# Hybrid decoder layer on eight cores: row-wise sums of squares for the last 14 tiles, and another order of the first and the attention loads

## What was changed

For tiles 18 to 31 the sum of squares is no longer a Gram product on TensorE. A second copy of x with tokens on partitions, `xs`, is given to the kernel in float32; a row tile of it (128x1024) is loaded on SyncE's queue two tiles ahead, and one ScalarE activation squares it and sums along the row, one tile ahead. The row buffers lie in places that are free then: three in the slabs of K and Q for tiles 18 and 19, and one, for tiles 20 to 31, where the masks of the attention lie later; the masks therefore come in one load, asked for at tile 31.

The first x loads no longer wait for one another; tiles 4 to 11 come in loads of two tiles instead of four, those of 8 to 11 earlier; the loads of weight chunk 3 come later and wait for tile 11. The first head's V is read back in two parts (tiles 0 to 27, asked for at tile 29, and the rest at the end); the second head's V waits for the late masks, and `w_out` waits for it and is asked for twelve attention units later. The loads of the residual x (`load_h`) and of the cross-attention's weights are placed otherwise between the heads. The DMA model of `order()` has two queues that share the bandwidth in place of one.

```diff
@@ order()
-        SEM, DMA_LAT, BW = 0.12, 2.2, 210e3
+        SEM, DMA_LAT, BW, SHARE = 0.12, 2.0, 240e3, {"pool": 90e3, "hw": 190e3}
...
-                bus = max(bus, free[e]) + o.nbytes / BW
-                o.end = bus + DMA_LAT
+                q, other = ("pool", "hw") if e == "pool" else ("hw", "pool")
+                t0 = max(bus[q], free[e] + (3.5 if e == "pool" else 0.0))
+                beside = max(0.0, bus[other] - t0)
+                if beside * SHARE[q] >= o.nbytes:
+                    bus[q] = t0 + o.nbytes / SHARE[q]
+                else:
+                    bus[q] = t0 + beside + (o.nbytes - beside * SHARE[q]) / BW
+                o.end = bus[q] + DMA_LAT
@@ first loads
-        load_x(2, 1, r=[("x", 0)])
-        load_x(3, 1, r=[("x", 1)])
+        load_x(2, 1)
+        load_x(3, 1)
         load_w(1, 0, r=[("ws", 0)])
         load_w(1, 1, r=[("ws", 1)])
-        load_x(4, 4, r=[("x", 2)])
+        load_x(4, 2)
+        load_x(6, 2)
@@ sums of squares
+        ROW0 = 18
+        rowb = [view(SLAB[i + 1] + 16 * KB, 1024, F32) for i in range(3)] + [view(202 * KB + 512, 1024, F32)]
+        def row_i(T):
+            return T % 3 if T < 20 else 3
+        def load_row(T):
+            DMA("sp", rowb[row_i(T)], xs_d[T], (), [("xrow", row_i(T))])
         def gunit(T):
-            for kc in range(8):
-                MM(psb[7][:, 0:128], xs(T, kc), xs(T, kc), kc == 0, kc == 7, [("x", T)], [("ps", 7)])
             i = T % 8
-            STT(junkD, psb[7][:, 0:128], 1.0 / D, ident, ALU.mult, ALU.mult, [("ps", 7), "ident"], [("s0", i)], acc=st(S0, i))
+            if T < ROW0:
+                for kc in range(8):
+                    MM(psb[7][:, 0:128], xs(T, kc), xs(T, kc), kc == 0, kc == 7, [("x", T)], [("ps", 7)])
+                STT(junkD, psb[7][:, 0:128], 1.0 / D, ident, ALU.mult, ALU.mult, [("ps", 7), "ident"], [("s0", i)], acc=st(S0, i))
+            else:
+                j = row_i(T)
+                ACT(rowb[j], rowb[j], AF.Square, [("xrow", j)], [("xrow", j), ("s0", i)], scale=float(D) ** -0.5, acc=st(S0, i))
@@ what is asked for at which unit
-                ("k", 4): [lambda: load_x(8, 4)], ("k", 6): [lambda: load_x(12, 4)], ("k", 9): [lambda: load_x(16, 4)],
-                ("k", 5): [lambda: load_w(3, 0)], ("k", 7): [lambda: load_w(3, 1)],
+                ("v", 1): [lambda: load_x(8, 2)], ("v", 3): [lambda: load_x(10, 2)], ("k", 6): [lambda: load_x(12, 4)], ("k", 9): [lambda: load_x(16, 4)],
+                ("k", 8): [lambda: load_w(3, 0, r=[("x", 11)]), lambda: load_w(3, 1, r=[("x", 11)])],
...
-                ("v", 20): [lambda: load_x(24, 4), lambda: WLOAD(mk16, mask_d[:, 0:256], ["mk16"]),
-                            lambda: WLOAD(mk4, mask_d[:, 256:1280], ["mk4"]),
-                            lambda: WLOAD(mk1_0, mask_d[:, 1280:2304], [("mk1", 0)])],
-                ("v", 24): [lambda: load_x(28, 4)]}
+                ("v", 20): [lambda: load_x(24, 4)],
+                ("v", 31): [lambda: WLOAD(view(202 * KB + 512, 2304, BF16), mask_d[:, 0:2304], ["mk16", "mk4", ("mk1", 0)] + over([("xrow", 3)]))],
+                ("v", 24): [lambda: load_x(28, 4)], ("v", 29): [lambda: load_v(0, 0)]}
...
             if T not in seen:
                 seen.add(T)
-                gunit(T)
+                if T < ROW0:
+                    gunit(T)
+                if T + 1 >= ROW0 and T + 1 < 32:
+                    gunit(T + 1)
+                if T + 2 >= ROW0 and T + 2 < 32:
+                    load_row(T + 2)
@@ attention
-        load_v(0)
+        load_v(0, 1)
         def late_loads():
             WLOAD(view(142 * KB, 3072, BF16), mask_d[:, 2304:5376], [("mk1", i) for i in (1, 2, 3)] + [("~", k) for k in wkeys([4, 5])])
-            load_v(1)
+            load_v(1, r=[("mk1", 1)])
+        def wout_loads():
             for i in range(2):
-                WLOAD(wout[:, i * 4096:(i + 1) * 4096], w_out_d[:, i * 4096:(i + 1) * 4096], [("wout", i)] + [("~", k) for k in stage1_small])
+                WLOAD(wout[:, i * 4096:(i + 1) * 4096], w_out_d[:, i * 4096:(i + 1) * 4096], [("wout", i)] + over(stage1_small),
+                      r=[("v16", 1)])
...
                 if v == 1:
                     late_loads()
+                if v == 13:
+                    wout_loads()
                 if r4 == 3 and g == 0:
                     if h + 2 < 4:
                         load_v(h + 2)
-                    if h != 2:
-                        load_h(h)
                     if h == 1:
+                        load_h(0)
+                    if h == 2:
                         DMA("sp", memf, mem_d, (), ["memf"] + over(slabkeys(1)))
-                    if h == 2:
                         for i in range(2):
                             WLOAD(wckv[:, i * 4096:(i + 1) * 4096], w_ckv_d[:, i * 4096:(i + 1) * 4096],
                                   [("wckv", i)] + over(vkeys(0)))
+                        load_h(1)
                     if h == 3:
                         WLOAD(wcq, w_cq_d, ["wcq"] + over(slabkeys(3)))
+                        load_h(3)
                         WLOAD(wco, w_co_d, ["wco"] + over(slabkeys(3)))
```

More of the change, by code:

```diff
@@ L104, in order @@
     def order(self):
-        SEM, DMA_LAT, BW = 0.12, 2.2, 210e3
+        SEM, DMA_LAT, BW, SHARE = 0.12, 2.0, 240e3, {"pool": 90e3, "hw": 190e3}
         avail = {e: [] for e in self.ENGS}
         free = {e: 0.0 for e in self.ENGS}
-        bus = 0.0
+        bus = {"pool": 0.0, "hw": 0.0}
         placed = [False] * len(self.ops)
@@ L252, in build_program @@
     xt_d = dt("xt", [32, 128, 1024], F32)
+    xs_d = dt("xs", [32, 128, 1024], F32)
     xr_d = dt("xr", [4, 128, 4096], F32)
@@ L309, in TR, with ACT @@
             P.op("pe", lambda e: e.transpose(out=out, in_=in_, identity=ident), r, w, 0.057)
-        def ACT(out, in_, func, r, w, bias=None, scale=None):
-            kw = {}
+        def ACT(out, in_, func, r, w, bias=None, scale=None, acc=None):
+            kw = {} if acc is None else {"accum_out": acc}
             if bias is not None:
@@ L585, in evac @@
                         CP("act" if j == 0 else "dve", o, i_, [("ps", b)],
-                           [("QT", h, g, jt) for h in range(4)] + ([("~", k) for k in [("ws", i) for i in range(4)] + [("vst", i) for i in range(4, 8)]] if jt < 4 else []))
+                           [("QT", h, g, jt) for h in range(4)] + ([("~", k) for k in [("ws", i) for i in range(4)] + [("vst", i) for i in range(4, 8)] + [("xrow", i) for i in range(3)]] if jt < 4 else []))
             at(slot + 1, lnexp)
@@ new lines, in build_program @@
+                ("v", 24): [lambda: load_x(28, 4)], ("v", 29): [lambda: load_v(0, 0)]}
+        VB = [164 * KB, 124 * KB]
+        wkeys = lambda cs: [("w", c, kc) for c in cs for kc in range(8)]
+        vb_old = [[("x", T) for T in range(20, 28)], wkeys([2, 3, 4])]
+        v16 = [view(VB[i], 4096, BF16) for i in range(2)]
+        v4 = [view(VB[i] + 8 * KB, 2560, BF16) for i in range(2)]
+        v1 = [view(VB[i] + 13 * KB, 17 * 128, BF16) for i in range(2)]
+        attnT = view(108 * KB, 4 * 2048, BF16)
@@ new lines, in build_program @@
+        mk1 = [mk1_0] + [view(142 * KB + i * 2 * KB, 1024, BF16) for i in range(3)]
+        Pt = [view(156 * KB + i * 2 * KB, 1024, BF16) for i in range(4)]
+        rdt = [view(154 * KB, 512, F32), view(Z + 16 * KB, 512, F32)]
+        wout = view(Z, 8192, BF16)
+        stage1_small = [("qs", i, j, h) for i in range(3) for j in range(2) for h in range(4)] + [("rt1", i) for i in range(2)] + [("rt2", i) for i in range(2)] + \
+                       [("vst", i) for i in range(4)] + [("ust", i) for i in range(3)]
@@ new lines, in load_v @@
+        def load_v(h, part=None, r=()):
+            i = h % 2
+            old = over(vb_old[i]) if h < 2 else []
+            vd = v_dram[h]
+            dep = {0: range(28), 1: range(28, 32), None: range(32)}[part]
+            allv = [("vd", T) for T in dep] + list(r)
+            o16 = v16[i].rearrange("p (a c) -> p a c", a=2)
+            s16 = vd.rearrange("(a p r) d -> p a (r d)", a=2, r=16)
+            o4, s4 = v4[i].rearrange("p (a c) -> p a c", a=5), vd[1536:4096].rearrange("(a p r) d -> p a (r d)", a=5, r=4)
+            o1, s1 = v1[i].rearrange("p (a c) -> p a c", a=17), vd[1920:4096].rearrange("(a p) d -> p a d", a=17)
+            if part is None:
+                DMA("sp", o16, s16, allv, [("v16", i)] + old)
+                DMA("sp", o4, s4, allv, [("v4", i)] + old)
+                DMA("sp", o1, s1, allv, [("v1", i)] + old)
+            elif part == 0:
+                DMA("sp", o16[:, 0:1, :], s16[:, 0:1, :], allv, [("v16a", i)] + old)
+                DMA("sp", o16[0:96, 1:2, :], s16[0:96, 1:2, :], allv, [("v16b", i)] + old)
+                DMA("sp", o4[:, 0:4, :], s4[:, 0:4, :], allv, [("v4a", i)] + old)
+                DMA("sp", o1[:, 0:13, :], s1[:, 0:13, :], allv, [("v1a", i)] + old)
+            else:
```

(5 more changed lines are left out.)

## The computation

```python
def rms_norm(x, g):
    xf = x.astype(jnp.float32)
    y = xf * lax.rsqrt(jnp.mean(xf * xf, axis=-1, keepdims=True) + EPS)
    return (y * g.astype(jnp.float32)).astype(x.dtype)

# per layer
proj = rms_norm(h, mix_norm_g) @ w_in      # 1024 -> 3072: q (3 groups x 4 heads), k, v, u (pooling)
q, k = rope(rms_norm(q)) * 128**-0.5, rope(rms_norm(k))
attn = softmax over keys t - j*dilation, (window, dilation) in (128,1), (512,4), (2048,16), merged
h = h + concat(attn, pool_mixer(u)) @ w_out
h = h + cross_attention(rms_norm(h), rms_norm(mem))      # 256 memory tokens
h = h + swiglu(rms_norm(h))                              # 1024 -> 2 x 2816 -> 1024
```

## Where the time went without the edit

| | |
|---|---|
| time, median of 3 runs | 1014.95 us (1014.15 to 1016.04) |
| the profiled execution's own time | 1013.88 us |
| its span, slowest core (core 1) | 1012.3 us |
| spans of the eight cores | 998.9 to 1012.3 us |
| PE busy | 953.9 us, 94% |
| DVE / ACT / POOL busy | 446.1 / 386.1 / 170.5 us |
| chain that ended last, share of the span | PE 88%, DMA 4%, DVE 2%, ACT 2%, issue 2% |
| DMA | 96.45 MB, mean 95 GB/s |

### Profiler output for the unedited kernel

The page is one execution under the profiler, slowest core; times in us unless marked ns, Lnnn a source line. Parts: engine busy times, 40 slices in busy tenths (PEclk is TensorE's granted clock), DMA queues, the critical chain, the costliest instruction groups (busy, mean ns, idle before and its releaser), DMA issues.

```text
span 1012.3 us, 16727 instructions; the slowest of 8 cores (998.9 to 1012.3 us)
## 1 busy us (share of the span) xinstructions
PE 953.9 (94%) x5716; PEld 474.3 (47%) x5716; DVE 446.1 (44%) x970; ACT 386.1 (38%) x726; POOL 170.5 (17%) x253
## 2 busy tenths in 40 slices
PE   1789999999998799989999999999999999999998
PEld 1345545555556575434443444444444444444443
DVE  2437793666774457656787221122261212211111
ACT  2436656555558785436784111112110111111000
POOL 1214453333340002111220000010110000010000
PEclk9989999999999999999999999999999999999999
DMA  9876434020039779400220345448476255539471
GB/s 220 207 139 162 116 54 77 14 51 12 11 101 182 226 214 194 114 0 1 37 48 1 47 79 84 84 74 125 97 130 138 42 84 84 83 61 138 80 143 59
DMA packets 65587, 96.45 MB, mean 95 GB/s; under 512 B 27616, under 2 KB 38752, under 8 KB 63328
## 3 DMA queue, kind: packets, MB, share of 16 engines
q0 software_dynamic: 28496, 50.96, 32.5%
q1 hardware_dynamic: 19968, 40.09, 12.5%
q10 hardware_dynamic: 17040, 4.33, 2.0%
HBM read 133.74 MB, written 12.58 MB: 145 GB/s over the span
## 4 chain that ended last, share of the span: by engine, by line
PE 88%; DMA 4%; DVE 2%; ACT 2%; issue 2%; ACTq 1%; POOL 0%; SPq 0%; DVEq 0%; POOLq 0%
PE psall L306 86%; DMA arena<-v_scr 3%; ACT arena L317 2%; PE psall L309 2%; DMA arena<-xt 1%; DVE arena L335 1%; ACTq L352 1%; DVE arena L324 1%; DVE arena L339 0%; DVE arena L329 0%; POOL arena L324 0%; ACT L317 0%; DVE arena L346 0%; SPq L352 0%; DVEq L203 0%
## 5 line engine op out<-in xcount | busy, mean ns | idle before, releaser
L306 PE MATMUL psall<-arena 128*128 128x512 bf16 (+4 forms) x5396 | 943.1, 335 | 51.4 <-DMA arena<-xt 14.8
L306 PEld LDWEIGHTS psall<-arena 128*128 128x128 bf16 x5396 | 454.2, 100 | 517.9 <-issue 87.0
L317 ACT ACTIVATE arena<-psall 128x512 bf16<-128x512 f32 (+4 forms) x350 | 226.1, 670 | 321.6 <-PE psall L306 295.7
L324 POOL TENSOR_TENSOR arena<-arena 128x256 f32<-128x256 bf16 (+5 forms) x192 | 124.7, 661 | 334.4 <-DVE arena L335 160.1
L324 DVE TENSOR_TENSOR arena<-arena,psall 128x512 bf16<-128x512 f32 x88 | 60.5, 688 | 238.9 <-PE psall L306 235.0
L317 ACT ACTIVATE arena<-arena 128x512 f32<-128x512 f32 (+5 forms) x292 | 114.8, 410 | 125.0 <-DVE arena L324 67.2
L324 DVE TENSOR_TENSOR arena<-psall,arena 128x512 f32<-128x512 f32 (+1 forms) x128 | 86.4, 687 | 149.7 <-PE psall L306 144.9
L335 DVE SCALAR_TENSOR_TENSOR arena<-psall,arena 128x128 bf16<-128x128 f32 (+2 forms) x372 | 111.2, 357 | 58.4 <-ACT arena L317 29.4
L324 DVE TENSOR_TENSOR arena<-arena 128x1024 bf16<-128x1024 bf16 (+3 forms) x86 | 57.9, 676 | 42.2 <-ACT arena L317 31.0
L339 DVE TENSOR_REDUCE arena<-arena 128x4 f32<-128x512 bf16 x80 | 54.0, 681 | 48.6 <-ACT arena L317 48.5
L355 POOL DMA_DIRECT2D arena<-w_gu_t x22 | 16.5, 753 | 290.6 <-PE psall L306 290.6
(11 more groups left out here) (14 smaller groups left out, 15.7 us busy)
## 6 DMA issues: line engine op xcount, KB each, us to landing
arena<-w_gu_t POOLq DMA_DIRECT2D x22, 1024.0 KB, 8.6
arena<-w_in_t SPq DMA_DIRECT2D x12, 1024.0 KB, 7.9
arena<-w_d_t POOLq DMA_DIRECT2D x8, 1408.0 KB, 18.0
arena<-xr SPq DMA_DIRECT2D x4, 2048.0 KB, 13.0
outT<-arena SPq DMA_DIRECT2D x32, 256.0 KB, 4.0
arena<-xt POOLq DMA_DIRECT2D x7, 1024.0 KB, 12.1
v_scr<-arena ACTq DMA_DIRECT2D x32, 128.0 KB, 2.7
arena<-v_scr SPq DMA_DIRECT2D x4, 1024.0 KB, 8.0
```

Source lines behind the costliest of these rows:

```text
L306: P.op("pe", lambda e: e.matmul(out, lhsT=lhsT, rhs=rhs, start=start, stop=stop), r, w, max(0.056, 0.003 + size(out) / 2400))
L317: P.op("act", lambda e: e.activation(out=out, in_=in_, func=func, **kw), r, w, 0.18 + 0.00085 * size(out))
L324: P.op(eng, lambda e: e.tensor_tensor(out=out, in0=in0, in1=in1, op=op), r, w, dcost(eng, size(out), per))
```

## Measured

Faster: a run takes 2.4% less time than it did.

The changed kernel takes 990.86 us (median); the ratio to the kernel before is 0.9758, 95% interval 0.9735 to 0.9781: about 24 us faster, below the forecast range of 993 to 1009. The profiled execution took 989.08 us, its slowest core spans 987.5 us (core 5).

A forecast was written before the change was run, and what follows sets the result against it. TensorE was taken to wait for first loads, ScalarE and VectorE until about 80 us, run without a gap to 300 us, then wait in the attention. Gains 6.3 + 4 + 3 = 13.3 us gave 1001.5 us, range 993 to 1009.

The forecast's parts named there:

- the sum: Whole kernel: three gains, 6.3 + 4 + 3 = 13.3 us, giving about 1001.5 us.
- the slower rival: New issue order starves first weights, masks come after first scores; 5 us lost at either place, 1019 us; chance 0.05 slower.
- The Gram term: Projection groups on TensorE: fourteen tiles each lose eight Gram matmuls of 0.45 us together, saving 6.3 us.
- The start: 30 to 80 us: x loads in halves and later weights return about half of 8.7 us TensorE idle time, 4 us.
- The attention: Start of attention, TensorE idle 5.0 and 4.1 us: loading 28 tiles' V early and w_out late returns perhaps 3 us.
- The masks: Start of attention: masks, asked for only at tile 31, may take back some of the 3 us; no size given.

## Review

### Why the prediction was wrong

The direction was right; the time, 990.86 us against 1001.5, lies below the range of 993 to 1009. The main cause of the measured gain is one that the sum did not contain: the new DMA model of the kernel's own list schedule. Put alone into the kernel before, with no load added, moved or split and no arithmetic changed, it takes 16.1 of the 24 us off (998.46 us, ratio 0.9841, 0.9826 to 0.9857). One number of the old model is enough: with its bandwidth at 300e3 instead of 210e3 bytes per us, and nothing else changed, the kernel before took 997.11 us.

Lengths below are medians over the eight cores of one profiled execution each, between marks in the trace: the issue of the 16th V store, the first and last exponential of the attention, and the issue of the first load of the gate-up weights.

- **The step that failed** is the sum: 6.3 us for the Gram products, 4 us for the first loads and 3 us for the attention. It gave the new issue order no term, although the change contains the new model; the order stood only in the slower rival, as a way to lose. The old model put all transfers on one bus of 210e3 bytes per us. Behind the last heads the kernel before loads four blocks of 128x4096 float32 (8.4 MB) from 387.8 us on; by the old model's rate, as an estimate, that is 8.4 MB / 210e3 = 40 us. In the trace the last of them landed at 416.5 us, 29 us after the first issue, and the DMA share was 0.01 from 420 us on. The schedule thus took loads for late that had landed and ordered the work accordingly; TensorE then waited for a norm at 435 to 442 us with nothing to fill the gap. With the new model those waits vanish, though the four loads take as long as before (27.4 to 30.2 us on the eight cores against 26.8 to 29.1), and the stretch from the last exponential to the first gate-up load takes 105.3 instead of 111.5 us. The forecast did not look behind the attention at all, though the trace of before shows these waits on an idle DMA.

- **The Gram term was right**, as far as the runs can tell. Taking 14 Gram products of 0.45 us each off TensorE was to give 6.3 us; with Gram products for all tiles the changed kernel took 997.37 us, 6.5 us more, and 6.1 us of it lie between the 16th V store and the first exponential. The squares on ScalarE and 7 MB of row loads cost nothing that can be seen. (TensorE was not quite without a gap from 80 to 300 us, as the forecast had it: in the kernel before 1.5 us were idle between 110 and 170 us.)

- **The start: right size by luck, wrong cause.** Half of 8.7 us of idle time was to come back from x loads in halves and from later weights. The stretch to the 16th V store did shrink from 103.3 to 98.0 us, but with only the order model changed in the kernel before it is 97.3, and in the changed kernel with its first loads put back it is 98.2 (986.47 us against 990.86 in all). The moved loads close TensorE's gaps from 30 to 50 us and lose time from 50 to 80 us, where TensorE is idle 7.2 to 12.0 us on the eight cores; on the slowest of them ScalarE waits 11.8 us for a V store to land.

- **The attention: 3 us said, 8.0 us measured** (80.2 to 72.2). Reading the first head's V in two parts, which the forecast named, had nothing to win: in the kernel before, core 1, V had landed at 302 us, ahead of the first exponential at 306. What the loads gave is in the second head, 22.4 to 19.1 us: its last V load was 32 us on its way beside the masks and `w_out` (issued at 303.5 us, landed at 335.8), and 10 us in the changed kernel. With the loads around the attention put back the changed kernel took 994.54 us, 3.7 us more, and its attention 76.6 us, 4.4 us more. The other 3.6 us are not settled: the order model alone takes 1.7 us off the attention of the kernel before, but the old model put back into the changed kernel adds only 0.6. The masks, now asked for at tile 31, took nothing back: from the last V store to the first exponential it is 17.8 us before and 18.0 after.

- **The slower rival** had the new issue order starve the first weights and bring the masks after the first scores, 1019 us. It saw that order could cost, but at the wrong place. What does cost is the new loads under the old model: 1031.03 us, 17 us slower than before. So the order model is worth 16.1 us in the kernel before and 40 us in the changed one, and the prices of the parts (16.1, 6.5 and 3.7 us, each measured with the rest in another state) need not add up to the 24 us.

What stays open: how much of the order's gain at the start and in the attention comes from which transfer, why the new loads lose so much under the old model, and whether the first loads cost 4 us or nothing.

### What to carry to other kernels

Where a program orders instructions by a cost model, the model's numbers are part of the kernel, and a change of the model needs a term in the forecast. Compare its transfer times with the landings in the trace first: here one bandwidth that was too low cost about 18 us (997.11 us with it raised, 1014.95 before), the fourteen Gram products 6.5. The sign in a profile is an engine that waits for another one, again and again, while the DMA engines are silent and work that does not need the awaited result stands behind it. And lengths between equal marks (the n-th store, the n-th exponential), over all cores, show where the time went better than idle sums do when the order of work has changed.

### What the runs showed of the hardware that was not expected

A store of 128 KB that usually lands in 2 to 4 us (medians 2.7 us in the kernel before, 3.7 in the changed one) took 32 us in the changed kernel, core 5, when issued at 40.4 us beside several bulk loads, and four stores issued from 40.4 to 57.8 us all landed between 72.7 and 74.1 us. On the eight cores the slowest store of the first 110 us took 28 to 32 us. ScalarE, which issues them, stops with them in two ways. It waits for an earlier store's landing (11.8 us on core 5), because the program reuses its four semaphores. And the issue itself can take long when three stores are still on their way: 7.94 us in the kernel before, 15.6 us in the changed kernel with the old order model. The number on their way does not decide it alone, since the store issued at 57.8 us, with three on their way too, took 0.37 us to issue. The queues of ScalarE, VectorE and GpSimd take their instructions strictly in order, says the Trainium skill's page "PSUM — Partial Sum Buffer", section "Engine vs sequencer instructions"; the traces agree, since ScalarE did nothing from 61.4 to 72.7 us, while the store's issue waited.

TensorE's idle time cost clock too: the records show only the full level (2.4 GHz) and the half one (1.2 GHz), and in the changed kernel, core 5, the half level ran from 68.3 us for 13.7 us, after TensorE had stopped at 65.5 us; the first 24 matmuls after the stop took 6.91 us, where the same group at the full level takes 4.06.
